# Order of the three matmul products and place of the weight waits in the linear layers of a two-layer decoder step

### What does this kernel compute?

```python
def rmsnorm(x, g):
    xf = x.astype(jnp.float32)
    y = xf * lax.rsqrt(jnp.mean(xf * xf, axis=-1, keepdims=True) + NORM_EPS)
    return (y * g.astype(jnp.float32)).astype(x.dtype)

def sq_relu_mlp(xn, w1, w2):
    hid = jax.nn.relu(xn @ w1)
    return (hid * hid) @ w2

    for layer in range(DEPTH):
        hp = rmsnorm(xp, norm_mix_g[layer])
...
        xp = xp + yp.astype(xp.dtype)          # mixer: x @ w_in, attention and recurrence, @ w_out
...
        mk, mv = mem_kv(mem_prompt, mem_norm_g[layer], mem_w_k[layer], mem_w_v[layer], mem_k_norm_g[layer])
        xp = xp + mem_attend(rmsnorm(xp, norm_mem_g[layer]), mk, mv, mem_w_q[layer], mem_q_norm_g[layer],
                             mem_w_o[layer]).astype(xp.dtype)
...
        xp = xp + sq_relu_mlp(rmsnorm(xp, norm_mlp_g[layer]), mlp_w1[layer], mlp_w2[layer]).astype(xp.dtype)
```

### Which lines change?

In a half unit the three products of one input tile now follow each other, tile by tile, instead of two products for all eight tiles and then the third. The wait for w_lo moves to the head of the half unit, beside that for w_hi. The group waits for the inputs stand only in the first unit of a layer; for that the first round of four units is written out ahead of the loop. The inputs of w2 are waited for in groups of four hidden tiles in the first unit of each quarter, instead of all 16 at the head of each round. Other engines' programs are not touched.

```diff
+        def inputs_split(groups):
+            return lambda pe, g: pe.wait_ge(x_lo, groups[g] + 1)
+
-        def unit_pe(pe, w, j, it, hi, lo, cols, groups=None):
+        def unit_pe(pe, w, j, it, hi, lo, cols, arrived=None):
 
             bank = PS[:, (w.tile + j) % 4, 0:cols]
             pe.wait_ge(tile_free, it * 4 + (w.tile + j + 1))
@@
+                last = half == w.per - 1
                 pe.wait_ge(w_hi, it * (4 * w.per) + (w.chunk + c + 1))
-                for k in range(kc):
-                    if groups and (half * kc + k) % 4 == 0:
-                        pe.wait_ge(x_lo, groups[(half * kc + k) // 4] + 1)
-                    h = WH[:, buf, k * P:(k + 1) * P]
-                    pe.matmul(bank, h, hi[:, half * kc + k, 0:cols], start=(half == 0 and k == 0), stop=False)
-                    pe.matmul(bank, h, lo[:, half * kc + k, 0:cols], start=False, stop=False)
-                if half == w.per - 1:
+                if last:
                     pe.wait_ge(ring_used, w.seg.used(j, it))
                 else:
                     pe.wait_ge(w_lo, it * 4 + (w.half + j + 1))
                 for k in range(kc):
+                    if arrived and (half * kc + k) % 4 == 0:
+                        arrived(pe, (half * kc + k) // 4)
+                    h = WH[:, buf, k * P:(k + 1) * P]
+                    pe.matmul(bank, h, hi[:, half * kc + k, 0:cols], start=(half == 0 and k == 0), stop=False)
+                    pe.matmul(bank, h, lo[:, half * kc + k, 0:cols], start=False, stop=False)
                     mm = pe.matmul(bank, WL[:, buf, k * P:(k + 1) * P], hi[:, half * kc + k, 0:cols],
-                                   start=False, stop=(half == w.per - 1 and k == kc - 1))
+                                   start=False, stop=(last and k == kc - 1))
                 mm.then_inc(w_used, 1)
@@
         def lin_pe(pe, w, groups, cols=T):
-            with pe.Fori(0, w.n // 4) as it:
+            for j in range(4):
+                unit_pe(pe, w, j, 0, XH, XL, cols, inputs_split(groups) if j == 0 else None)
+            with pe.Fori(0, w.n // 4 - 1) as i:
                 for j in range(4):
-                    unit_pe(pe, w, j, it, XH, XL, cols, groups)
-            for u in range(w.n // 4 * 4, w.n):
-                unit_pe(pe, w, u, 0, XH, XL, cols, groups)
+                    unit_pe(pe, w, j, i + 1, XH, XL, cols)
 
         def mlp_pe(pe, w, n, groups):
 
-            with pe.Fori(0, 4) as q:
-                with pe.Fori(0, 4) as it:
+            def hidden_split(q):
+                return lambda pe, g: pe.wait_ge(hid_lo, q * KT + (n * 4 * KT + 4 * g + 4))
+
+            def rounds(q, first, hi, lo, arrived):
+                for j in range(4):
+                    unit_pe(pe, w, first + j, q * 8, hi, lo, T, arrived if j == 0 else None)
+                with pe.Fori(0, 3) as i:
                     for j in range(4):
-                        unit_pe(pe, w, j, q * 8 + it, XH, XL, T, groups)
-                with pe.Fori(0, 4) as it:
-                    pe.wait_ge(hid_lo, q * KT + (n * 4 * KT + KT))
-                    for j in range(4):
-                        unit_pe(pe, w, j + 4 * 4, q * 8 + it, HH, HL, T)
+                        unit_pe(pe, w, first + j, q * 8 + i + 1, hi, lo, T)
+
+            def quarter(q, arrived):
+                rounds(q, 0, XH, XL, arrived)
+                rounds(q, 16, HH, HL, hidden_split(q))
+            quarter(0, inputs_split(groups))
+            with pe.Fori(0, 3) as i:
+                quarter(i + 1, None)
```

More of the change, by code:

```diff
@@ L834, in side_pe @@
             for u in range(w.n):
-                unit_pe(pe, w, u, 0, XH, XL, cols, groups)
+                unit_pe(pe, w, u, 0, XH, XL, cols, inputs_split(groups) if u == 0 else None)
                 for i in range(HM):
@@ L997, in units @@
             def units(j, it):
-                unit_pe(pe, w, j, it, XH, XL, T, groups)
+                unit_pe(pe, w, j, it, XH, XL, T, inputs_split(groups) if isinstance(it, int) and it + j == 0 else None)
             def ret(j, h):
@@ L1642, in odd_pe @@
             for u in range(w.n):
-                unit_pe(pe, w, u, 0, XH, XL, T, groups)
+                unit_pe(pe, w, u, 0, XH, XL, T, inputs_split(groups) if u == 0 else None)
                 if u == 1:
```

### What did one profiled run look like?

How to read it: one execution, slowest core, us unless ns; L and a number is a source line. 1 busy time by engine, 2 the same in 40 slices (tenths; PEclk the granted TensorE clock), 3 DMA queues, 4 the chain that set the end, 5 groups by cost and what they waited for, 6 DMA issues and landing times.

```text
span 3288.8 us, 61325 instructions
## 1 busy us (share of the span) xinstructions
PE 3080.5 (94%) x23330; PEld 2951.0 (90%) x23330; DVE 1810.9 (55%) x2854; ACT 1424.8 (43%) x1969; POOL 55.9 (2%) x103
## 2 busy tenths in 40 slices
PE   7999988798899999999999997889789999999998
PEld 7999985697799999999999995589789999999998
DVE  5554545455655656555566575555565455454553
ACT  4344662356533333333344584455753333333332
POOL 0000000000000000000001000000000000000000
PEclk9999999899999999999999998889989999999999
DMA  6444439745445555455445445444444444444442
GB/s 230 157 154 143 148 131 390 275 152 184 153 166 189 181 173 198 165 194 178 173 169 178 158 142 192 164 166 154 154 167 160 159 160 159 165 162 158 165 154 104
DMA packets 100126, 569.42 MB, mean 173 GB/s; under 512 B 12098, under 2 KB 13250, under 8 KB 46002
## 3 DMA queue, kind: packets, MB, share of 16 engines
q1 hardware_dynamic: 87698, 520.02, 44.9%
q0 software_dynamic: 8864, 39.00, 3.5%
q10 hardware_dynamic: 3456, 8.91, 0.8%
HBM read 552.12 MB, written 15.76 MB: 173 GB/s over the span
## 4 chain that ended last, share of the span: by engine, by line
PE 89%; DVE 4%; DMA 3%; ACT 2%; issue 1%; SPq 0%; DVEq 0%; ACTq 0%; POOL 0%; POOLq 0%
PE ps L621 27%; PE ps L628 27%; PE ps L622 27%; DMA spare<-in_dil_v 3%; PE ps L1041 0%; PE ps L1862 0%; PE ps L2001 0%; DVE x_lo L583 0%; DVE arena L1898 0%; PE ps L1535 0%; PE ps L1852 0%; DVE stats L2075 0%; DVE stats L1882 0%; PE ps L1401 0%; ACT x_hi L577 0%
## 5 line engine op out<-in xcount | busy, mean ns | idle before, releaser
L621 PE MATMUL ps<-x_hi,w_hi 128*128 128x288 f32 (+1 forms) x4560 | 1260.9, 302 | 56.9 <-DVE x_lo L583 29.9
L622 PE MATMUL ps<-x_lo,w_hi 128*128 128x288 f32 (+1 forms) x4560 | 1241.0, 298 | 0.0
L596 ACT ACTIVATE w_hi<-ring 128x1024 fp32r<-128x1024 f32 (+1 forms) x842 | 856.4, 1037 | 875.0 <-PE ps L628 865.5
L604 DVE TENSOR_TENSOR w_lo<-ring,w_hi 128x1024 fp32r<-128x1024 f32 (+1 forms) x842 | 975.0, 1199 | 53.1 <-ACT w_hi L596 53.1
L621 PEld LDWEIGHTS ps<-x_hi,w_hi 128*128 128x128 f32 x4560 | 870.3, 191 | 72.5 <-issue 51.0
L622 PEld LDWEIGHTS ps<-x_lo,w_hi 128*128 128x128 f32 x4560 | 872.6, 191 | 3.3
L628 PE MATMUL ps<-x_hi,w_lo 128*128 128x288 f32 (+1 forms) x4560 | 708.4, 297 | 2.0 <-DVE w_lo L604 2.0
L628 PEld LDWEIGHTS ps<-x_hi,w_lo 128*128 128x128 f32 x4560 | 647.6, 190 | 2.4 <-DVE w_lo L604 2.4
L621 PE MATMUL ps<-hid_hi,w_hi 128*128 128x288 f32 x2048 | 557.1, 297 | 16.0 <-DVE hid_lo L766 16.0
L622 PE MATMUL ps<-hid_lo,w_hi 128*128 128x288 f32 x2048 | 555.1, 297 | 0.0
L621 PEld LDWEIGHTS ps<-hid_hi,w_hi 128*128 128x128 f32 x2048 | 386.5, 189 | 17.8 <-issue 17.8
(11 more groups left out here) (416 smaller groups left out, 2035.9 us busy)
## 6 DMA issues: line engine op xcount, KB each, us to landing
ring<-in_mlp SPq DMA_DIRECT2D x256, 1024.0 KB, 4.9
ring<-in_ev_w_in SPq DMA_DIRECT2D x56, 1024.0 KB, 5.0
ring<-in_od_w_in SPq DMA_DIRECT2D x37, 1024.0 KB, 4.9
ring<-in_w_out SPq DMA_DIRECT2D x32, 1024.0 KB, 4.9
ring<-in_dil_k SPq DMA_DIRECT2D x32, 640.0 KB, 8.9
spare<-in_dil_v SPq DMA_DIRECT2D x32, 640.0 KB, 11.4
ring<-in_mem_w_kv SPq DMA_DIRECT2D x16, 1024.0 KB, 4.9
cmp_pages<-in_cmp POOLq DMA_DIRECT2D x64, 256.0 KB, 2.8
```

What stands on the lines that cost most here:

```text
L596: act.activation(WH[:, (w.chunk + c) % CHUNKS, 0:cw], slot(w.seg, j)[:, half * CH:half * CH + cw], ACT.Copy).then_inc(w_hi, 1)
L604: dve.tensor_tensor(WL[:, (w.chunk + c) % CHUNKS, 0:cw], slot(w.seg, j)[:, half * CH:half * CH + cw], WH[:, (w.chunk + c) % CHUNKS, 0:cw]. ...
L621: pe.matmul(bank, h, hi[:, half * kc + k, 0:cols], start=(half == 0 and k == 0), stop=False)
L622: pe.matmul(bank, h, lo[:, half * kc + k, 0:cols], start=False, stop=False)
```

### How fast was the old version?

| what | value |
|---|---|
| time, median of 3 runs (lowest to highest) | 3298.29 us (3295.81 to 3300.74) |
| span of the profiled execution | 3288.8 us |
| TensorE matmuls busy | 3080.5 us, 94% of the span |
| TensorE weight loads busy | 2951.0 us, 90% |
| VectorE busy | 1810.9 us, 55% |
| ScalarE busy | 1424.8 us, 43% |
| share of TensorE in the chain that ended last | 89% |
| of it lines 621, 628, 622 (the three products) | 27% each |
| mean granted TensorE clock (share of full) | 0.966 |

### Faster or slower?

About level: a run takes 0.26% less time than it did.

The kernel after took 3289.39 us (median of 10 runs, 3285.33 to 3290.34), the kernel before in the same comparison 3298.1 us: ratio 0.9974, 95% interval 0.9966 to 0.9983. That is 8.7 us or 0.26% less, where the forecast was 3294 us and no change that counts. In the new kernel lines 629, 630 and 631 are w_hi·x_hi, w_hi·x_lo and w_lo·x_hi.

What follows compares the result with a forecast made beforehand. The prediction took TensorE to bound the time where the change acts, its linear-layer matmuls following without a gap. Its terms summed as 3298.3 - 16 + 24 - 12 = 3294 us, range 3268 to 3312 us.

Steps and rivals of the forecast that it cites:

- The group waits of w2: At the eight switches from w1 to w2, TensorE's 2.0 us wait for the last split hidden tile goes: -16 us.
- The late heads: In each layer's first unit TensorE also waits for the weights' remainders before starting: +24 us in all.
- The saving in every half unit: In 826 half units, dropping one of two disturbed places saves 0.015 us each: -12 us, the softest term.
- The rival in the forecast: Matmul pitch stays as it is, every late head is paid in full: 3306 us, slower; chance of slower 0.28.

### Why was the prediction right in its sum and off in two of its steps?

The measured time, 3289.4 us, lies within the predicted range and 4.6 us under the predicted 3294 us. The forecast was no change that counts; the measured one is a small gain, 0.17 to 0.34%. The main cause of the outcome is that two terms of about 20 us nearly cancel, and a third of about 10 us decides the sign. Waiting for the inputs of w2 in groups of four hidden tiles, and not for all 16 at once, saves 19.5 us (added alone to the kernel before it gave 0.9941 of the time). The late start of the linear layers costs 22 us (with the first units put back to the old order the new kernel fell from 0.9974 to 0.9907 of the time before). The new order makes each half unit 0.0133 us shorter, about 10 us. -19.5 + 22 - 10 is -7.5 us; measured were -8.7 us.

The spans of the profiled executions give a second account: -19.6 us for the group waits, +26.8 us for the late heads and -10 us for the order are -2.8 us, and the span went from 3288.8 to 3286.1 us, -2.7 us. So the three terms account for the outcome either way, but how large the gain is depends on the executions of the kernel before. Its median was 3298.1 us in one comparison and 3293.25 us in a later one, single executions took 3285.87 to 3300.74 us, and in the later comparison the mean granted clock went from 0.963 in the longest to 0.967 in the shortest. Its profiled execution was a short one: the recorded times are 1.6 to 1.7 us above their spans, so a span of 3288.8 us stands for about 3290.4 us, an estimate. A number of clock falls behind w2's waits that changes from one execution to the next would explain this; only one was profiled, so it is not shown.

**The group waits of w2 were forecast at -16 us: right in kind, mis-sized.** The forecast took the idle time alone, eight waits of 2.0 us. The gaps cost more than they last. In each switch from w1 to w2 the first matmul of w2 began 2.16 us later than without the gap, as matmuls in a stream overlap by 0.16 us in the trace (0.29 us long, 0.13 us apart). In two of the eight the granted clock also fell to half behind the gap, in the second MLP's first and last switch (0.61 and 0.52 of full over 3.4 us from there, with 16 and 15 matmuls, against 25 matmuls at full clock in each of the other six); a fall costs 1.6 us. 8 x 2.16 + 2 x 1.6 is 20.5 us, and 19.5 us were measured. It is the trace that shows the size: the interval of that run, 0.9920 to 0.9962, is 12.5 to 26.4 us and holds the 16 us as well. The page of before showed only the 16.0 us; its clock row does not resolve a fall that short, a window over each switch does.

**The late heads were forecast at +24 us: about right.** The forecast counted 2.3 us for each of ten layers, the time between the first matmul and the end of the first split of the weights. In the trace the waits at the heads of nine of them grew by 2.3 to 2.9 us (the second MLP's from 2.87 to 5.38 us) and those of the two memory output projections by 0.7 us each. The tenth, the first layer of the program, was undersized: it starts 7.5 us later, of which 2.7 us come back within two units. All waits for the inputs and weights of a layer together grew from 58.9 to 88.7 us, 30 us more; with early heads the span fell by 26.8 us and the time by 22 us. As forecast, TensorE does not wait past the heads: all but 0.3 us of the 88.7 us stand at the twelve first matmuls.

**The saving in every half unit was forecast at -12 us: the size is near, the reason half right.** The forecast saw time lost around two places of a half unit, where the order turns or a wait stands, and let the change drop one of them. It did not say which of the two costs, the turn or the wait, and counted a quarter of the loss without a row for the quarter; that this came within 2 us is luck. With both waits at the head but the old order of products a half unit takes 3.2133 us, exactly as before the change. So it is the order that does it, and not the wait.

Nor do the matmuls now follow as closely as in the middle of the old half unit. In blocks, most follow each other after 127 to 133 ns, but the first of a half unit takes 140 ns and eight in a row around the change to the third products take 134 to 145 ns; tile by tile, all follow after 132 to 135 ns, 133.3 ns in the mean. The new order is therefore no faster than the undisturbed stretch of the old one, it only has no such bump. Where the old order had no such row of eight, the new one is slower: half units of the memory projections, with 256 columns, grew from 2.820 to 2.853 us where no other matmul stands among them, and the short units of the memory output projections, of 12 matmuls, from 1.587 us (1.593 us in the second layer) to 1.600 us. Over 826 half units 0.0133 us would be 11 us; with these taken off, and a gain of some 0.018 us in each of the 186 half units of the mixers' input projections, it is about 10 us. What makes the eight matmuls slow in the old order is open; no run here separates it further.

The Trainium skill, page "TensorE: Matmul & The Clock Gate", section "Back-to-back issue gap", gives the isolated gap between matmuls at full clock as columns / 2.4 + 2.5 ns, which for 288 columns is an estimate of 122.5 ns, and says that in a stream of weight loads and matmuls both set the spacing. The trace does not show 122.5 ns: it has 133.3 ns in the new order and about 131 ns in the undisturbed stretch of the old one, each matmul with a weight load of its own, and the measurement decides.

**What the forecast did not see is that the terms are not independent.** With w2's wait for all 16 tiles put back into the new kernel it took 3322.6 us, 0.89% over the kernel before, where 22 - 10 us of the other two terms would be 0.4%. Its gaps are shorter, 14.2 us in eight pieces, but in the profiled execution the granted clock fell to half behind all eight instead of two. That is about 10 us of the difference of 17 us; 4 us more lie in the sparse attention of the second layer, which took 182.4 us there and 178.1 us before and was not edited, and the rest is open, as is why the clock fell at every switch. So without the group waits the change would have been a clear loss.

The rival in the forecast, 3306 us with every late head paid and no gain from the order, was wrong in its second half: the heads were paid, and the order did gain.

### What carries over to other kernels?

Count a wait on the critical engine with what follows it: look at the granted clock over the first matmuls behind each wait, not at the idle time alone. When a change moves a wait from the middle of a unit to its head, the price lies in the first unit of every stage, where nothing has run ahead yet; the steady units may take the new order and the first ones keep the old, which here was worth 22 us. When parts of a change have terms of opposite sign, time the parts: the best of these kernels was neither the one before nor the one after.

### What did the runs show of the hardware that was not expected?

An idle gap of TensorE of 1.8 to 2.0 us in an otherwise dense stream of matmuls was followed by a fall of the granted clock from 2.4 to 1.2 GHz, or not: at two of eight equal switches in the profiled execution of one kernel, at eight of eight in that of another whose gaps were shorter. Each fall cost about 1.6 us. And three products per input tile, in the same number of matmuls and weight loads with the same shapes, took 3.2000 or 3.2133 us per half unit by their order alone.
